# A two-layer decoder trunk on eight cores: the gated projections of an odd stage ahead of the output projection of the stage before

### Which function is being tuned?

```python
def odd_mixer(h, kv_bufs, w_in, rel_bias, sgu_ln_g, sgu_ln_b, sgu_w, sgu_b, w_out):
    z = h @ w_in
    qkv, du, dv = jnp.split(z, (C_QKV, C_QKV + D_WIDTH), axis=-1)
    ...
    # three groups of dilated attention, combined by softmax over their log sums
    oc = jnp.sum(wts[..., None].astype(h.dtype) * jnp.stack(outs, axis=0), axis=0).reshape(Bn, L, C_WIDTH)
    u = jax.nn.gelu(du)
    vn = layernorm(jax.nn.gelu(dv), sgu_ln_g, sgu_ln_b)
    ...
    mixed = jnp.einsum('gts,bnsgd->bntgd', ws, vg) + sgu_b[:, :C].T[None, None, :, :, None]
    od = u * mixed.reshape(Bn, L, D_WIDTH)
    y = jnp.concatenate([oc, od], axis=-1) @ w_out
    return y, new_bufs, vn

def trunk(x, gla_s, convb_buf, kv_bufs, ffn_buf, p):
    for layer in range(DEPTH):                # layer 0 even, layer 1 odd
        h = rmsnorm(x, p['norm_pre_mix'][layer])
        ...                                   # y = even_mixer(h) or odd_mixer(h)
        x = x + rmsnorm(y, p['norm_post_mix'][layer])
        h = rmsnorm(x, p['norm_pre_ffn'][layer])
        f, fb = conv_ffn(h, ffn_buf[layer], ...)
        x = x + rmsnorm(f, p['norm_post_ffn'][layer])
```

### What does the change do?

For the odd stages of P1 and P3 TensorE's and ScalarE's gated part moves from the start of the stage to the end of the stage before, behind attention and ahead of the output projection; TensorE's border then stands behind the first query projection. In each odd stage of a prompt group the first half of the output projection claims its four banks at once, does the two gate chunks (2, 3), then chunk 0 for all four, then chunk 1. ScalarE waits for the last read of the old gate values before it overwrites them. The sample group is as before.

```diff
@@ -1140,21 +1140,38 @@
     mm.then_inc(*N[sig].up(key))
 
 
-def pe_out(N, pe, place, sig, names, cat, nk, waits):
+def pe_out(N, pe, place, sig, names, cat, nk, waits, early=()):
 
     T = tokens(place)
     for half in range(2):
         i = WNUM[place, names[half]]
         w = wview(N, i)
         pe_wait_w(N, pe, i)
+        ahead = early if half == 0 else ()
+        order = sum(ahead, ()) + tuple(k for k in range(nk) if k not in sum(ahead, ()))
+        banks = []
+        for oc in range(4) if ahead else ():
+            ps, freed = N.claim(("y",) + place + (oc,))
+            pe_wait_bank(pe, N, freed)
+            banks.append(ps)
+            for k in ahead[0]:
+                pe.wait_ge(*waits(k))
+                pe.e.matmul(ps[:, 0:T], lhsT=w[:, k, oc * 128:(oc + 1) * 128], rhs=cat(k), start=(k == order[0]), stop=False)
+        for k in sum(ahead[1:], ()):
+            pe.wait_ge(*waits(k))
+            for oc in range(4):
+                pe.e.matmul(banks[oc][:, 0:T], lhsT=w[:, k, oc * 128:(oc + 1) * 128], rhs=cat(k), start=False, stop=False)
         for oc in range(4):
             o = half * 4 + oc
             key = ("y",) + place + (o,)
-            ps, freed = N.claim(key)
-            pe_wait_bank(pe, N, freed)
-            for k in range(nk):
+            if ahead:
+                ps = banks[oc]
+            else:
+                ps, freed = N.claim(key)
+                pe_wait_bank(pe, N, freed)
+            for k in order[len(sum(ahead, ())):]:
                 pe.wait_ge(*waits(k))
-                mm = pe.e.matmul(ps[:, 0:T], lhsT=w[:, k, oc * 128:(oc + 1) * 128], rhs=cat(k), start=(k == 0), stop=(k == nk - 1))
+                mm = pe.e.matmul(ps[:, 0:T], lhsT=w[:, k, oc * 128:(oc + 1) * 128], rhs=cat(k), start=(k == order[0]), stop=(k == order[-1]))
             mm.then_inc(*N[sig].up(key))
             if o >= 2:
                 pe_sum_y(N, pe, place, o - 2)
@@ -2150,11 +2167,17 @@
     return ("pe_odd", key)
 
 
-def pe_odd(N, pe, kind, g):
-    place, T = od_names(kind, g)
-    wait_tables(N, pe)
-    B, up = N.od[kind], N["pe_odd"].up
-    isP, nt = kind == "P", T // 128
+GATED_AHEAD = (("P", 1, "odd", 1), ("P", 3, "odd", 1))
+
+
+def gated_ahead(place):
+    return place in GATED_AHEAD
+
+
+def pe_gated(N, pe, place):
+    kind, g = place[0], place[1]
+    T, up = tokens(place), N["pe_odd"].up
+    nt = T // 128
     i = WNUM[place, "O6"]
     w = wview(N, i)
     pe_wait_w(N, pe, i)
@@ -2166,16 +2189,27 @@
             pe_wait_h(N, pe, place, k)
             mm = pe.e.matmul(ps[:, 0:256], lhsT=N.hT[:, k, t * 128:(t + 1) * 128], rhs=w[:, k, 256:512], start=(k == 0), stop=(k == 7))
         mm.then_inc(*up(key))
-        if t == min(1, nt - 1):
+        if t == min(1, nt - 1) and not gated_ahead(place):
             pe_border(N, pe, stage_before(place))
     for c in range(2):
         pe_proj(N, pe, place, "pe_odd", ("u", kind, g, c), w, c * 128, 128, T)
     N.wfree[i] = ("pe_odd", ("u", kind, g, 1))
+
+
+def pe_odd(N, pe, kind, g):
+    place, T = od_names(kind, g)
+    wait_tables(N, pe)
+    B, up = N.od[kind], N["pe_odd"].up
+    isP, nt = kind == "P", T // 128
+    if not gated_ahead(place):
+        pe_gated(N, pe, place)
     for bn, c0, ncn in (("O0", 0, 4), ("O1", 4, 2)):
         i = WNUM[place, bn]
         pe_wait_w(N, pe, i)
         for ci in range(ncn):
             pe_proj(N, pe, place, "pe_odd", ("q", kind, g, c0 + ci), wview(N, i), ci * 128, 128, T)
+            if c0 + ci == 0 and gated_ahead(place):
+                pe_border(N, pe, stage_before(place))
         N.wfree[i] = ("pe_odd", ("q", kind, g, c0 + ncn - 1))
     split = 8 if isP else 2
     for kn, vn, c0, ncn, tiles in (("O2", "O4", 0, 4, range(split)), ("O3", "O5", 4, 2, range(split, len(kv_tiles(kind, g))))):
@@ -2216,9 +2250,11 @@
             pe_ahead(N, pe, place)
     if not isP:
         pe_cache(N, pe, accs)
+    if gated_ahead(stage_after(place)):
+        pe_gated(N, pe, stage_after(place))
     N.release(held)
     pe_out(N, pe, place, "pe_odd", ("OO0", "OO1"), lambda k: B.catO[:, k, :], 4,
-           lambda k: (N["dve_odd"], ("catO", kind, g) if k < 2 else ("gmlp", kind, g, nt - 1)))
+           lambda k: (N["dve_odd"], ("catO0" if k == 0 and isP else "catO", kind, g) if k < 2 else ("gmlp", kind, g, nt - 1)), ((2, 3), (0,)) if isP else ())
 
 
 def pe_mix(N, pe, kind, g):
@@ -2347,12 +2383,12 @@
             act.e.copy(out=v_tile(N, kind, g, n), in_=N.bank(key)[:, 256:512]).then_inc(*N.frees(key, "act_odd", ("v", kind, g, n)))
 
 
-def act_odd(N, act, kind, g):
-    place, T = od_names(kind, g)
-    wait_tables(N, act)
-    B, up = N.od[kind], N["act_odd"].up
-    isP, nt = kind == "P", T // 128
-    act_border(N, act, stage_before(place))
+def act_gated(N, act, place):
+    kind, g = place[0], place[1]
+    T, B = tokens(place), N.od[kind]
+    nt = T // 128
+    if gated_ahead(place):
+        act.wait_ge(N["dve_odd"], ("gmlp",) + stage_before(place)[0:2] + (3,))
     for t in range(nt):
         key = ("gm", kind, g, t)
         act.wait_ge(N["pe_odd"], key)
@@ -2361,6 +2397,16 @@
         key = ("u", kind, g, c)
         act.wait_ge(N["pe_odd"], key)
         act.e.activation(out=B.uT[:, c, :], in_=N.bank(key)[:, 0:T], func=AF.Gelu_apprx_tanh).then_inc(*N.frees(key, "act_odd", key))
+
+
+def act_odd(N, act, kind, g):
+    place, T = od_names(kind, g)
+    wait_tables(N, act)
+    B, up = N.od[kind], N["act_odd"].up
+    isP, nt = kind == "P", T // 128
+    act_border(N, act, stage_before(place))
+    if not gated_ahead(place):
+        act_gated(N, act, place)
     for cg in range(6):
         key = ("q", kind, g, cg)
         act.wait_ge(N["pe_odd"], key)
@@ -2403,6 +2449,8 @@
             act_ahead_root(N, act, place)
     if not isP:
         act_cache(N, act)
+    if gated_ahead(stage_after(place)):
+        act_gated(N, act, stage_after(place))
     for o in range(8):
         act_y(N, act, place, "pe_odd", o)
 
```

### Where does the old version spend its time?

How to read it: one execution, slowest core, us unless ns; L and a number is a source line. 1 busy time by engine, 2 the same in 40 slices (tenths; PEclk the granted TensorE clock), 3 DMA queues, 4 the chain that set the end, 5 groups by cost and what they waited for, 6 DMA issues and landing times.

```text
span 2752.1 us, 41838 instructions; the slowest of 8 cores (2726.8 to 2752.1 us)
## 1 busy us (share of the span) xinstructions
PE 2077.8 (75%) x12969; PEld 1104.0 (40%) x12969; DVE 1608.0 (58%) x2809; ACT 1361.1 (49%) x2713; POOL 501.1 (18%) x888
## 2 busy tenths in 40 slices
PE   3858739999788998985944299978686255599985
PEld 2323304444444444342413044445454154544444
DVE  1674926685446957465864875956535221285954
ACT  2454526675345767345443285745344121175843
POOL 3000001222000312010000031321101054431322
PEclk9968859999888999997967599999897555599997
DMA  9999863799952556483564156656768676656776
GB/s 151 174 142 148 133 76 123 164 201 194 169 118 87 189 171 218 150 197 77 138 116 141 58 198 207 223 189 245 150 173 165 176 283 249 246 201 204 235 206 217
DMA packets 134387, 474.76 MB, mean 173 GB/s; under 512 B 15795, under 2 KB 77533, under 8 KB 102787
## 3 DMA queue, kind: packets, MB, share of 16 engines
q1 hardware_dynamic: 68123, 314.74, 36.1%
q0 software_dynamic: 63024, 151.83, 31.6%
q10 hardware_dynamic: 3024, 5.51, 0.7%
HBM read 501.31 MB, written 156.33 MB: 239 GB/s over the span
## 4 chain that ended last, share of the span: by engine, by line
PE 41%; DVE 18%; DMA 17%; issue 11%; SPq 5%; ACT 4%; POOL 2%; another core or an unknown queue 1%; DVEq 1%; ACTq 0%; POOLq 0%
PE ps L1139 15%; PE ps L1797 10%; DVE ffn_P_c0t L1943 5%; DMA od_S_cst<-c 5%; DMA wslot<-wsc 4%; PE ps L1157 4%; PE ps L1404 2%; DVE ffn_P_act L1952 2%; DMA tile<-xp 2%; DVE yT_P L1094 2%; DMA wsc<-w_in_even 2%; PE ps L1003 1%; PE ps L1297 1%; PE ps L2148 1%; DMA y_p<-tile 1%
## 5 line engine op out<-in xcount | busy, mean ns | idle before, releaser
L1139 PE MATMUL ps<-hT,wslot 128*128 128x512 bf16 (+1 forms) x4760 | 916.6, 355 | 98.4 <-DMA wslot<-wsc 42.0
L1139 PEld LDWEIGHTS ps<-hT,wslot 128*128 128x128 bf16 x4760 | 441.4, 101 | 561.2 <-issue 125.9
L1906 ACT ACTIVATE ffn_P_c0t<-ps,ffnp 128x512 f32<-128x512 f32 x352 | 278.4, 791 | 89.3 <-DVE ffn_P_act L1952 89.3
L1797 PE MATMUL ps<-ffn_P_act,wslot 128*128 128x512 bf16 x1408 | 315.6, 380 | 0.2
L1946 DVE SCALAR_TENSOR_TENSOR ffn_P_c0t<-ffn_P_up,ffnp,ffn_P_c0t 128x512 f32<-128x512 f32 x352 | 264.4, 751 | 37.7 <-DVE ffn_P_c0t L1943 1.4
L1943 DVE SCALAR_TENSOR_TENSOR ffn_P_c0t<-ffn_P_up,ffnp,ffn_P_c0t 128x512 f32<-128x512 f32 x352 | 262.3, 745 | 6.0 <-ACT ffn_P_c0t L1906 5.1
L1094 DVE TENSOR_TENSOR yT_P<-yT_P,rstd_post 128x512 f32<-128x512 f32 x128 | 86.4, 686 | 304.5 <-ACT rstd_post L1044 304.5
L1582 DVE SCALAR_TENSOR_TENSOR ev_P_cc<-ev_P_ub,cbp,ev_P_cc 128x512 f32<-128x512 f32 x360 | 246.4, 743 | 0.5
L1903 ACT COPY ffn_P_up<-ps 128x512 f32<-128x512 f32 x352 | 207.1, 588 | 8.7 <-PE ps L1139 8.6
L1797 PEld LDWEIGHTS ps<-ffn_P_act,wslot 128*128 128x128 bf16 x1408 | 137.7, 98 | 167.0 <-issue 4.9
L1754 POOL COPY ffn_P_up<-hal 128x4 f32<-128x4 f32 x176 | 88.2, 501 | 519.2 <-ACT sq L1171 361.0
(11 more groups left out here) (339 smaller groups left out, 2932.7 us busy)
## 6 DMA issues: line engine op xcount, KB each, us to landing
wslot<-wsc SPq DMA_DIRECT2D x205, 1024.0 KB, 7.7
s_kv<-c POOLq DMA_DIRECT2D x128, 510.0 KB, 9.4
od_S_cst<-c SPq DMA_DIRECT2D x16, 2048.0 KB, 8.7
wsc<-w_up POOLq DMA_DIRECT2D x20, 1024.0 KB, 126.5
od_S_cst<-c SPq DMA_DIRECT2D x16, 1024.0 KB, 9.6
s_kv<-c POOLq DMA_DIRECT2D x32, 504.0 KB, 9.5
wslot<-wsc SPq DMA_DIRECT2D x20, 768.0 KB, 9.0
wslot<-wsc SPq DMA_DIRECT2D x25, 512.0 KB, 5.8
```

The lines of the kernel that those rows point to most:

```text
L1139: mm = pe.e.matmul(ps[0:M, 0:T], lhsT=w[:, k, col0:col0 + M], rhs=N.hT[:, k, 0:T], start=(k == 0), stop=(k == 7))
L1797: mm = pe.e.matmul(N.down[o][:, 0:T], lhsT=w[:, j - k0, oc * 128:(oc + 1) * 128], rhs=B.act[:, j, :], start=(j == 0), stop=(j == 21))
L1906: act.e.activation(out=cd, in_=psv, func=AF.Identity, bias=N.ffnp[:, ch, prow + 3:prow + 4], scale=N.ffnp[:, ch, prow + 2:prow + 3]).then_inc(
```

### How long did it take before?

| | |
|---|---|
| median of 3 times | 2822.39 us (2756.61 to 2984.0) |
| profiled execution | 2753.68 us; span of its slowest core 2752.1 us |
| spans of the cores | 2726.8 to 2752.1 us, granted clock 0.840 to 0.845 |
| TensorE matmul busy | 2077.8 us, 75% |
| VectorE busy | 1608.0 us, 58% |
| ScalarE busy | 1361.1 us, 49% |
| chain that ended last | PE 41%, DVE 18%, DMA 17%, issue 11%, SPq 5% |
| odd stages of P0, P1 on TensorE | about 700 to 870 us |
| odd stages of P2, P3 on TensorE | about 1900 to 2115 us |

### What did the forecast say?

TensorE idling for VectorE at odd-stage ends was the target. Gains of 8, 3 and some 1 each from two groups, less 3, made 10 us: 2744 us from the profile, 2812 from the median; named 2780, range 2735 to 2835.

### What happened to the run time?

The kernel needs nearly the same time, 0.37% less.

The kernel after the change takes 2748.51 us (median of 20 runs, 2741.64 to 2918.93). The kernel before takes 2760.25 us over 20 runs. The ratio is 0.9963, 95% interval 0.9949 to 0.9977, so 10.2 us less, with 6.3 to 14.1 inside the interval; the two medians over all runs lie 11.7 us apart. That is the 10 us of the prediction's sum. The time that it named, 2780 us, is 20 us above the kernel before and 31 us above the kernel after; its range held 2748.51.

A forecast was written before the change was run, and what follows sets the result against it.

The forecast's parts named there:

- the prediction's sum: Whole kernel: 8 us at the first boundary, 3 at the second, 1 each from the other two prompt groups, less 3: 10 us.
- the first boundary: From P0 to P1: gate work moved into TensorE's 11.47 us idle gap and earlier projection matmuls were to save 8 us.
- the projections of P1 and P3: Output projections of the two prompt groups without a gate behind them: early matmuls were to save some 1 us each.
- 7.3 us of gate: Next stage's gated matmuls moved into the gap: 3.8 us for 256 columns and 3.5 us for 512 columns.
- 2 of the projection: At P0 to P1, ScalarE's copies begin about 1.4 us sooner and follow without the gap: about 2 us.
- 1 off for the border: At P0 to P1, about 1 us lost because VectorE's border starts only 2.5 us sooner while TensorE arrives far earlier.
- Second boundary: From P2 to P3: TensorE waits 5.38 us for a weight; its load can start 3 us sooner, so 3 us gained.
- The route to the slower side: Gate at 0.39 us a matmul ends after VectorE, delaying projection and weight load about 5 us: 2827 us; over 2% slower 0.03.
- The allowance of 3 us for waits that keep their place: Taken off the summed gains for DMA waits that would not move: 3 us.

### Why the sum came out and the named time was wrong

**Main cause of the outcome.** The change takes 10.2 us off (ratio 0.9963, interval 0.9949 to 0.9977). Of this, 8.0 us come from one boundary, from the first prompt group P0 to the second, P1: from the last attention matmul of P0 to the first value projection of P1 TensorE needs 39.6 us instead of 47.6, because the gate's projections now run in the 11.5 us in which it had waited for VectorE. Another 1.9 and 2.0 us come from the output projections of P1 and P3, where the new order of terms lets all but four of the first 16 matmuls run before VectorE's last product. The boundary P2 to P3, built in the same way, brings nothing (49.7 to 49.9 us). These stretches add up to 11.7 us, inside the interval of the total.

**The step that failed: from the sum to the time.** The prediction had a sum of 10 us and took it from two bases, the profiled execution (2744 us) and the median of three times (2812 us), and named 2780 in between. The three times were 2756.61, 2822.39 and 2984.0; the profiled execution, at 2753.68, agreed with the lowest within about 0.1%. Over 20 runs the kernel before takes 2760.25 us, so 2780 forecast a slower kernel beside a text that argued for a faster one. Taken from the two values that agreed, the sum gives 2744 to 2747 us; 2748.51 was measured.

**The sum itself is partly luck.** It was 8 us for the first boundary, 3 for the second, 2 for the projections of P1 and P3, less 3. The stretches show 8.0, nothing (0.2 us longer), 3.9, and 1.5 us that the total has less than they do: a boundary that paid nothing is made up for by projections that paid double and by an allowance twice as large as what is missing.

**First boundary, predicted 8 us, measured 8.0.** Three kernels with the same code there give 8.0 to 9.1 us. The size holds, the terms inside it do not. The prediction added 7.3 us of gate and 2 of the projection and took 1 off for the border (the post-norm of P0, done in P1's stage). The projection gave nothing there and the border cost nothing. TensorE at the head of P1 before the change had the gate's 7.3 us and one more wait, which went with it (core 7):

```profile
778.52 1.91 PE L2167 MATMUL ps<-wslot,hT 128*128 128x256 bf16 x16 [0.93 <-ACT rstd_post L1042]
```

The moved 7.3 us of work took 12 us in the gap (763.17 to 775.15 on core 1). For 8.4 of them, with the tiles of 256 columns, the granted clock was 0.50, the lower of its levels of 1.2 and 2.4 GHz; then it rose, and it had been 1.00 where the same work stood before. The first tiles also waited for VectorE's `hT`, the normalised input of P1. So the work overran VectorE's products by about 1 us, and the projection ended as far behind the attention as before (21.8 us in both). The Trainium skill ("TensorE: Matmul & The Clock Gate", "Part 1: The HAM clock gate") gives 1.2 GHz as the state after idling, at which a matmul's spacing is its columns divided by 1.2 GHz; by that rule, an estimate of 0.21 us for 256 columns, and the trace agrees with 0.22. Behind P2's attention, with the cache copies left out, the same work ran at a granted clock of 1.00 and took 7.0 us; there the boundary paid 10.1 us.

**What the gap consists of.** The prediction filled it with two reciprocals and two multiplies. In P0 these take 8.2 of the 11.5 us (756.82 to 765.03 on core 7). Ahead of them VectorE still finishes `hT` for the next group, and the moved gate's first tiles wait for just that:

```profile
752.85 4.06 DVE L1058 SCALAR_TENSOR_TENSOR hT<-xT,gains,rstd_pre 128x512 bf16<-128x512 f32 x6
756.82 3.35 DVE L2486 RECIPROCAL od_P_rd<-ps 128x512 f32<-128x512 f32 x1
```

**VectorE's border, predicted 2.5 us sooner.** It came later: its first multiply stands 25.9 us behind the last attention matmul before and 27.2 us after (medians of six cores). ScalarE now needs a table load of 1.28 us between the gate's Gelu and the border's root, and the sums stand behind a query projection. It cost nothing visible: from P1's first value projection to its last attention matmul the stage takes 51.0 us before and 51.1 after.

**The order of the projection.** The prediction said that of the 12 early matmuls only the last term waits for attention. Four of them, those of chunk 0, wait for VectorE's first product too, 3.45 us on one core with the order changed alone. About 1 us each was forecast for the groups without a gate behind them; P1 gave 1.9 and P3 2.0. Behind P0's gate the forecast 2 us are not there. The order alone brings 3.1 us at this boundary (44.5 us), the gates ahead with the old order 9.5 (38.1), both together 8.0 (39.6). They fill the same idle time, and once the gate has overrun it, the new order only makes the projection longer, 9.7 us from its first matmul to its last instead of 8.2, as its first finished block needs 13 matmuls instead of 4.

**Second boundary, predicted 3 us, measured none.** The prediction saw that TensorE waits there for the query weight and that less work ahead of the wait only lengthens it. That was right: the fourth query projection ends 9.4 us sooner behind P2's last product, 25.3 instead of 34.7 us, and the wait grows from 2.9 to 12.2 us (medians of six cores), so that the next projection starts at 37.6 instead of 37.7. What failed is that an earlier issue brings an earlier landing. The load is issued about 2 us sooner (13.0 instead of 14.9 us behind P2's last product), but in both kernels it lands at about 37.4 us (medians; the cores spread over 4 to 6 us). It stands beside GpSimd's cache copies, all of them issued before it, and lands about when they run out: within 2.1 us of the last copy's landing on the cores before and 3.5 after. With P3's gate left in its place the load was issued at 12.0 and landed at 34.5 us, yet P3's first value projection came only 0.9 us sooner than before the change; how much an earlier issue is worth beside the copies stays open, but no kernel with them gained more than that 0.9 at this boundary. With the 20 copies behind P2's attention left out, the load of 512 KB landed in 3.6 us, TensorE did not wait, and the same change took 10.1 us off this boundary (44.9 to 34.8) and 19.6 us off the kernel. The Trainium skill ("DMA: Bandwidth & Descriptors", "Queues, rings and completion order") has each engine take turns between its queues by packets. The trace agrees while both queues move data: 73 packets of the copies to 82 of the weights in 8 us before, 74 to 75 after, though those of the copies carried 1.08 and 1.21 MB and those of the weights 0.34 and 0.31. By turns alone the load would also have moved from the start; its first packet came 6.4 to 8.4 us after its issue, against 0.9 to 1.3 without the copies. Why it starts so late is not shown.

**The route to the slower side** had two parts. The low clock is real (0.22 us for a matmul of 256 columns), but the projection was not pushed back: it started 0.6 us later (12.1 instead of 11.5 us behind the last attention matmul, medians) and ended no later than before.

**The allowance of 3 us for waits that keep their place** was a guess. The sample stage behind P3, from the end of P3's projection to the start of its own, takes 280 to 293 us on the cores before and 279 to 299 after; with that spread the traces cannot say whether P3's 2 us were given back there. Between the two kernels without P2's copies the four stretches add up to 23.0 us and the totals lie 19.6 apart, so something may be given back; where is open.

### What carries over to other kernels?

Before moving independent work into an idle gap, look at what the place that it leaves will wait for next: with a free weight the gain was 8 to 10 us for 7.3 us of moved work, with a weight whose load queues behind bulk copies it was nothing, and a load issued 2 us sooner landed no sooner. Two fillers of one gap add up only as far as the gap holds both: where the first took 7.0 us both paid, where it took 12 the second only changed what finishes first. And take a forecast of 0.4% from the base value that the profiled execution confirms; if repeats of one kernel differ by more than the sum, find out which of them belong together before naming a time.

### What was not expected of the hardware?

- The load of 512 KB that lands in 3.6 us without the copies takes 18.7 to 21.1 us beside them, five times as long, although the copies move only 3.7 MB in those 26 us. For the first 6.4 to 8.4 us it moves nothing.
- TensorE's clock stayed at 0.50 granted for 8.4 us although TensorE was busy for 7.53 of them (core 1), behind attention matmuls with gaps between them (0.71 granted over the 16 us before); for the 3.6 us behind them, up to the end of the moved work, it was 0.97.
- A reciprocal of 128x512 from PSUM takes 3.35 us on VectorE against 0.69 for a multiply; two of them make up most of the gap that the change fills.
